# Two transformer blocks on one core: the place of the value product in the softmax schedule

### What does this kernel compute?

```python
def forgetting_attention(q, k, v, log_f):           # first block, 8 heads
    F = lax.cumsum(log_f.astype(jnp.float32), axis=2)
    for i in range(s_len // BLOCK_Q):               # 4 blocks of 128 queries
        q0 = i * BLOCK_Q
        kend = q0 + BLOCK_Q
        z = jnp.einsum('bhtd,bhsd->bhts', q[:, :, q0:kend], k[:, :, :kend]) * scale
        z = z + F[:, :, q0:kend, None] - F[:, :, None, :kend]
        p = jax.nn.softmax(jnp.where(causal, z, NEG_INF), axis=-1)
        outs.append(jnp.einsum('bhts,bhsd->bhtd', p, v[:, :, :kend]))
...
def one_chunk(n):                                   # second block, 16 heads
    sc = jnp.einsum("bhqd,bhkd->bhqk", qn, kb) * scale + bias
    sc = jnp.where((n + key_chunk_off) >= 0, sc, -1e30)
    p = jax.nn.softmax(sc, axis=-1)
    return jnp.einsum("bhqk,bhkd->bhqd", p, vb)
```

### Which lines change?

The product of block b with the values, which stood in the step of block b+1's transposes, gets a step of its own right behind the step with block b's transposes. The list of a pair has 18 steps where it had 16.

```diff
         for b in range(4):
             yield [st("sm_max", (o, b), o.uses["zb", b], o.uses["st", b]) for o in two]
             yield [st("sm_exp", (o, b), o.uses["p", b]) for o in two]
-            visit = [st("sm_s", (two, b + 1), *(o.uses["z", b + 1] for o in two))] if b < 3 else []
-            if b:
-                visit.append(st("sm_pv", (two, b - 1, use), *([use] if b == 1 else [])))
-            yield visit + [st("sm_turn", (o, b), o.uses["tb", b], o.uses["pt", b]) for o in two]
-        yield []
-        yield [st("sm_pv", (two, 3, use))]
+            nxt = [st("sm_s", (two, b + 1), *(o.uses["z", b + 1] for o in two))] if b < 3 else []
+            yield nxt + [st("sm_turn", (o, b), o.uses["tb", b], o.uses["pt", b]) for o in two]
+            yield [st("sm_pv", (two, b, use), *([use] if b == 0 else []))]
         yield [st("out", o) for o in two]
```

### What did one profiled run look like?

One profiled execution on the slowest core, in us unless ns is written; L12 is line 12 of the kernel. 1 busy time (PEld: TensorE's weight loads), 2 busy tenths in 40 slices (PEclk: granted clock), 3 DMA queues, 4 the chain that ended last, 5 costly groups with the idle time before them and its releaser, 6 DMA issues.

```text
span 2415.8 us, 32449 instructions
## 1 busy us (share of the span) xinstructions
PE 2302.7 (95%) x12924; PEld 1812.1 (75%) x12924; DVE 1177.1 (49%) x1922; ACT 888.9 (37%) x1420; POOL 457.2 (19%) x323
## 2 busy tenths in 40 slices
PE   6999999999999999899999999999999999999997
PEld 4766667888888888676676677666687978888885
DVE  4434454444544444766676522555544444544444
ACT  4434555223322223334333332444424434222222
POOL 3122221001100112433443233000012101101001
PEclk8999999999999999999999899999999999999998
DMA  4212212333333333211121113222123412332322
GB/s 159 88 44 79 70 44 76 99 96 96 96 96 96 97 95 96 89 45 45 54 70 36 36 53 114 70 79 71 53 96 105 150 52 88 96 97 96 100 93 78
DMA packets 58213, 198.93 MB, mean 82 GB/s; under 512 B 6720, under 2 KB 6848, under 8 KB 57680
## 3 DMA queue, kind: packets, MB, share of 16 engines
q1 hardware_dynamic: 58064, 196.86, 25.6%
HBM read 194.67 MB, written 2.16 MB: 81 GB/s over the span
## 4 chain that ended last, share of the span: by engine, by line
PE 52%; DVE 3%; ACT 3%; issue 2%; POOL 1%; DMA 0%; SPq 0%; ACTq 0%; DVEq 0%; POOLq 0%
PE bank L968 14%; PE bank L974 13%; PE bank L970 13%; PE bank L923 11%; PE bank L926 1%; DVE gv L1746 1%; ACT whi L1385 0%; ACT bdpt L1535 0%; DVE gk L1746 0%; POOL wlo L2186 0%; ACT sqb L1419 0%; ACT cwt L1419 0%; DMA memx<-in_mem2T 0%; DVE fout L1746 0%; ACT sqb L1421 0%
## 5 line engine op out<-in xcount | busy, mean ns | idle before, releaser
L968 PE MATMUL bank<-hh,whi 128*128 128x512 f32 x1680 | 689.5, 410 | 34.7 <-ACT whi L1385 17.2
L974 PE MATMUL bank<-hh,wlo 128*128 128x512 f32 x1680 | 660.1, 393 | 3.2 <-DVE wlo L1743 2.7
L970 PE MATMUL bank<-hl,whi 128*128 128x512 f32 x1680 | 658.6, 392 | 1.5 <-DVE hl L1746 1.5
L1743 DVE TENSOR_TENSOR wlo<-stage,whi 128x1024 fp32r<-128x1024 f32 x260 | 343.5, 1321 | 303.5 <-ACT whi L1385 303.2
L1385 ACT ACTIVATE whi<-stage 128x1024 fp32r<-128x1024 f32 x340 | 357.3, 1051 | 343.6 <-PE bank L974 334.0
L968 PEld LDWEIGHTS bank<-hh,whi 128*128 128x128 f32 x1680 | 317.6, 189 | 109.9 <-ACT whi L1385 17.4
L974 PEld LDWEIGHTS bank<-hh,wlo 128*128 128x128 f32 x1680 | 317.2, 189 | 75.5 <-DVE wlo L1743 5.9
L970 PEld LDWEIGHTS bank<-hl,whi 128*128 128x128 f32 x1680 | 318.2, 189 | 64.8 <-issue 3.4
L2186 POOL TENSOR_TENSOR wlo<-stage,whi 128x1024 fp32r<-128x1024 f32 x80 | 193.9, 2424 | 442.2 <-ACT whi L1385 442.2
L1743 DVE TENSOR_TENSOR x<-bank,x 128x512 f32<-128x512 f32 x80 | 55.3, 691 | 154.2 <-PE bank L974 154.2
L2186 POOL TENSOR_TENSOR acc<-acc,sqb 128x512 f32<-128x512 f32 x42 | 56.8, 1352 | 279.9 <-ACT sqb L1398 279.3
(11 more groups left out here) (362 smaller groups left out, 3460.2 us busy)
## 6 DMA issues: line engine op xcount, KB each, us to landing
stage<-in_wall SPq DMA_DIRECT2D x340, 512.0 KB, 3.6
band<-in_toep SPq DMA_DIRECT2D x16, 256.0 KB, 4.5
x<-in_xT SPq DMA_DIRECT2D x8, 256.0 KB, 6.7
fb<-rowsf SPq DMA_DIRECT2D x8, 256.0 KB, 3.9
gbc<-rows SPq DMA_DIRECT2D x8, 256.0 KB, 3.2
gbc<-rowsc SPq DMA_DIRECT2D x16, 128.0 KB, 3.6
out_y<-fout SPq DMA_DIRECT2D x8, 256.0 KB, 2.2
cft<-in_cf SPq DMA_DIRECT2D x1, 1152.0 KB, 10.3
```

Of the source, the lines that this page charges most:

```text
L968: pe.matmul(o, wh, hi, start=j == 0, stop=False)
L970: pe.matmul(o, wh, lo, start=False, stop=False)
L974: i = pe.matmul(o, wl, hi, start=False, stop=end)
L1743: return dve.tensor_tensor(out, a, b, op)
```

### How long did it take before?

| what | value |
|---|---|
| time, median of 3 runs | 2415.79 us (2411.8 to 2417.54) |
| the profiled execution: time, span | 2417.54 us, 2415.8 us |
| TensorE matmul (PE) busy | 2302.7 us, 95% |
| TensorE weight load (PEld) busy | 1812.1 us, 75% |
| VectorE (DVE) busy | 1177.1 us, 49% |
| ScalarE (ACT) busy | 888.9 us, 37% |
| GpSimd (POOL) busy | 457.2 us, 19% |
| chain that ended last | PE 52%, DVE 3%, ACT 3%, issue 2%, POOL 1% |

### Faster or slower?

Change in run time: +0.54%.

The changed kernel takes 2427.51 us (median; 2424.74 to 2429.25), the kernel before 2414.39 us beside it: ratio 1.0054, 95% interval 1.0043 to 1.0065, so 13.1 us slower. The two profiled executions differ by less, with spans of 2421.5 and 2415.8 us: a stretch of the delta-rule stage, which the change doesn't touch, took 55.6 us at a granted clock of 0.88 in the execution shown of before, and 50.5 us at 1.00 in the one shown of after.

A forecast was written before the change was run, and what follows sets the result against it. The prediction took TensorE to bound the kernel where the change acts (busy 161.0 of 170 us forgetting, 197.6 of 218 us band). Its terms, -2.5 + 0.5 = -2 us, gave 2413.8 us, within 2407 to 2421.

The forecast's parts named there:

- The forgetting stage: a copy may come late, 0.5 us.: Forgetting stage: ScalarE, busy 97.2 of 170 us with a shared queue, may deliver a copy late; 0.5 us allowed as an estimate.
- Only its gaps can move, since no instruction is added or removed: TensorE, forgetting and band stages: only its idle gaps can change, at most about 9 and 20 us.
- no new wait for the moved products, since 1.43 us of matmuls cover 0.89 us.: Band pairs, blocks 0 to 2: six projection matmuls (1.43 us) cover the 0.89 us TensorE would idle for ScalarE's copy.
- The next pair's scores move into the wait of the first projection matmul, 2.5 us saved.: Band stage: the next pair's scores, 0.42 us, run inside six waits for ScalarE's copy of turned values; 2.5 us saved.
- The strongest way to the other side: twelve products wait for ScalarE's copies, near 2424 us.: Forgetting stage: twelve of sixteen products wait 0.89 us each, about 11 us, near 2424 us; slower overall was given 0.17.

### Why was the prediction wrong?

The prediction said 2413.8 us, 2 us faster, within 2407 to 2421; the kernel takes 2427.5 us, 13.1 us slower than the 2414.4 us of the kernel before.

**The main cause.** Two costs make up the loss: with both undone while the longer list stayed, the time was 2414.5 us against 2415.2 us before.

One is the order of ScalarE's work in the fourth pair of the forgetting stage. The list of a softmax pair grew from 16 to 18 steps, and lists are merged by the share that is done, so everything in it shifted against the gates beside it: the exponentials of blocks 2 and 3 fell behind two sigmoids. ScalarE works through its list in order; it stood for 4.99 us at a sigmoid whose product TensorE had not yet made, and block 3's exponentials, whose inputs were ready at 388.0 us, ran at 392.7 us only. TensorE then waited 2.55 us for the scaled weights. It waited 1.54 us more for the memory attention's weights, whose scaling took 2.71 us, beside an instruction of GpSimd, where it had taken 0.62 us. Behind these waits it ran at half the granted clock. The pair took 8.8 us more: 4.6 us of it are waits (5.7 against 1.1 us), and the half clock cost 1.8 us in the matmuls behind them (4.41 against 2.59 us). With those two exponentials put back ahead of the gates in the changed kernel, the stage took 5.7 us less and the kernel 2424.0 us.

The other is the place of the value products, at 0.20 us for each that stands alone between projection matmuls: with the products alone put back, the kernel took 2421.4 us, and the forgetting and the band stage 3.2 and 4.9 us less.

How the loss divides is not sharp. As differences to the kernel before, the changed kernel is at +13.1 us, with the products put back at +6.1, with the exponentials put back at +8.7, with both at -0.7: the exponentials are worth 4.4 us if they come first and 6.8 if they come last, with an uncertainty of 2 to 3 us on every figure. In the traces it is the other way round, 5.7 us of the forgetting stage with the moved products and 3.5 without (351.8 to 348.3). With the change in the fourth pair alone, exponentials and products together, the kernel took 2425.1 us, 9.8 us more than before.

The longer list itself has two effects that about cancel: with both costs undone the forgetting stage still took 4.9 us more than before, and seven band pairs some 4.6 us less.

**"The forgetting stage: a copy may come late, 0.5 us."** This is the step that failed. The stage grew from 343.4 to 355.0 us, 11.6 us where 0.5 were allowed, 8.8 us of it in its fourth pair. ScalarE was judged by its busy share, 97.2 of 170 us; what mattered was what stood ahead of what in its list.

**"Only its gaps can move, since no instruction is added or removed", and "no new wait for the moved products, since 1.43 us of matmuls cover 0.89 us."** The second is right for the seven band pairs with projections beside them, where no moved product waited. In the band stage the waits of the products went from 7.8 to 9.0 us, the 1.2 us more in the last pair, which has no projections; in the forgetting stage they went from none to 0.7 us. The first is wrong, and a term was missing from the sum: the spacing of TensorE's matmuls moved too. A product that stands alone between projection matmuls costs TensorE 0.20 us with no wait shown: start to start, 0.32 us into it and 0.34 us for the first matmul behind it where 0.23 us is usual. The band pairs took 28.25 us in the changed kernel and 27.66 us with the products back in their old place, 0.59 us for three. In the forgetting stage putting them back saved 3.2 us (355.0 to 351.8).

**"The next pair's scores move into the wait of the first projection matmul, 2.5 us saved."** The mechanism was right and the size too small. With the longer list and the old place, a band pair took 27.66 us after 28.33 us before, 0.67 us less. The wait fell from 1.30 to 0.87 us, which is 0.43; and the scores now stand beside the transposes of the values, so that one more place between projection matmuls falls away, which fits the 0.24 us left. Over seven pairs 0.67 us is 4.7 us, not 2.5 (the band stage took 5.1 us less). The moved products took 7 x 0.59 = 4.1 us of it back, which is why the band stage shows no difference (285.6 and 285.4 us).

**"The strongest way to the other side: twelve products wait for ScalarE's copies, near 2424 us."** The time came out within 4 us of that by luck; the mechanism did not hold. The products of the forgetting stage waited 0.7 us in all. What stood behind other work in ScalarE's queue was not the copies but the exponentials.

**A theory that fell on the way.** After the two traces the merge alone seemed to be the cause, since the moved products hardly waited. With the merge of the kernel before and the products alone brought forward, the kernel took 2430.3 us, 15.1 us more than before. Of the 1.13 us that each band pair grew by there, 0.58 us were a wait for ScalarE's copy, and 0.55 us showed in no wait, only in the time from pair to pair.

What stays open: why a group of small matmuls between projection matmuls costs TensorE these 0.20 us (nothing was run that takes it apart), and where the lower mean clock of the changed kernel's executions lies. It was 0.986 to 0.988 in eleven of twelve, and 0.988 to 0.993 in the kernel before; at a mean of 0.988 in both the loss is 7.6 us. With both costs undone it was 0.989 to 0.992, so the lower clock went away with them; but the trace of the changed kernel, at a mean of 0.990, shows of it only the 6 us in the fourth pair.

### What carries over to other kernels?

Where engines walk lists made ahead, a longer list moves every step of it against its neighbours: write down, for each in-order engine, which of its steps change places, and look for one that falls behind a step whose input comes late. In this kernel a small group of matmuls was cheapest next to other small groups; count the places where TensorE goes from one sort of matmul to the other, since they cost 0.20 us each here that no wait shows. Compare the time from one iteration to the next, not only the waits in it.

### What did the runs show of the hardware?

VectorE's scaling of the memory attention's weights took 2.71 us in the changed kernel, for two instructions that took 0.62 us in the kernel before; GpSimd's subtraction on the weights' low part ran beside it. From the timelines of VectorE and of GpSimd in the changed kernel:

```profile
395.06 2.71 DVE L1908 TENSOR_SCALAR sbW<-sbW,mmst 128x256 f32<-128x256 f32 x2
```

```profile
395.25 2.36 POOL L2183 TENSOR_TENSOR wlo<-stage,whi 128x1024 fp32r<-128x1024 f32 x1 [10.38 <-ACT whi L1382]
```

With the exponentials put back ahead of the gates the same scaling began at 394.33 us, ahead of GpSimd's subtraction at 395.12 us, and took 0.62 us. The Trainium skill, SBUF — State Buffer, "Who interferes with whom", says that VectorE in a mode that uses two ports and GpSimd shut each other out for a whole instruction, whoever came first; the trace agrees as far as it goes, with 2.71 us against 0.62 us and an end at 397.77 us, just behind GpSimd's at 397.61 us. In which mode VectorE ran no row shows.

The granted clock fell behind idle stretches of TensorE, but not behind each. In the changed kernel it was 0.50 from 396 to 402 us, behind waits of 2.55 and 1.54 us. With the exponentials put back, one wait of 2.44 us in the same place left it at 1.00. With the old list and the products in their new place, one wait of 1.88 us there was followed by 0.50 from 394 to 396 us.

A change between sigmoid and exponential on ScalarE costs a table load: in the changed kernel the loads at 383.59 and at 390.51 us took 1.28 us each, and one change, from the end of a sigmoid at 378.83 us to the start of an exponential at 380.15 us, took 1.32 us in all. The Trainium skill, ScalarE: Activation LUTs, "What ACT_TABLE_LOAD costs", gives 1283 ns for the load, which the trace bears out.
